# Keys and values of three heads projected tile by tile as the tokens arrive, the pool mixer beside the last three heads, scores in two halves of 64 rows

## The diff under test

- The token stage has new weights beside it: wk3 and wv3, the key and value columns of heads 0 to 2, loaded at the start. Two tiles behind the turned tokens TensorE projects keys and values of the three heads for each tile (kv_new, 384 columns), and one tile later turns the keys (k_new_turned). Tiles whose rows are outputs go through the stage buffers kst, ScalarE, GpSimd and a store; the others directly. The sample and meta tiles come first. The token buffers are three instead of four.
- Four slots hold keys and values (kv01, kv23). Beside head h TensorE projects the queries of head h + 1 and, up to head 4, the keys and values of head h + 3. Beside heads 5, 6 and 7 it computes mixer blocks 0 to 2, 3 to 5 and 6 to 7; VectorE's trailing means are fillers too. The mixer stage of its own is gone, and before head 0 only its queries are projected.
- The queries stand unpadded in QT. Every score matmul becomes two, one for each map, with 64 rows and half as many columns, into two banks; the layout of the exponentials follows.
- The barriers between token stage and the following one (e_act, e_dve) are gone. The residual hres is loaded in parts: four slots after the last mixer projection, the other five tiles after the last mixer result.

The diff, cut to its core:

```diff
+NKV = 3
...
+def _mixer(blocks):
+    def main(j):
+        return [(("um", j, 0, 0), 4096), (("um", j, 0, 1), 4096), (("um", j, 1, 0), 4096), (("um", j, 1, 1), 4096), (("um", j, 2, 1), 4096)]
+    def sums(j):
+        return [(("us", j), 500)] + [(("pl", j, st), 1500) for st in range(j // 2 + 2)]
+    def result(g):
+        return [(("uo", g, dc, t), 1024 if t < 2 else 256) for dc in range(2) for t in range(3)]
+    out, late = [], []
+    for j in blocks:
+        out += main(j) + late
+        late = (result(j // 2 - 1) if j % 2 == 0 and j else []) + sums(j)
+    return out, late
+def _beside(h):
+    if h < 0:
+        return _queries(0)
+    rest = _queries(h + 1) if h < 7 else []
+    if h < 8 - NKV:
+        return rest + _keys_values(h + NKV)
+    blocks = {5: (0, 1, 2), 6: (3, 4, 5), 7: (6, 7)}
+    late = _mixer(blocks[h - 1])[1] if h > 5 else []
+    main, own = _mixer(blocks[h])
+    if h == 7:
+        own += [(("pad",), 9000), (("pad",), 9000)] + [(("uo", 3, dc, t), 500) for dc in range(2) for t in range(3)]
+        return main[:5] + late + main[5:] + own
+    return rest + late + main
...
+SLICES = [("q", 0)]
+for _h in range(8):
+    SLICES += [("q", _h + 1)] if _h < 7 else []
+    SLICES += [("k", _h + NKV), ("v", _h + NKV)] if _h < 8 - NKV else [("u", _j) for _j in {5: (0, 1, 2), 6: (3, 4, 5), 7: (6, 7)}[_h]]
+SLICE_AT = {x: i for i, x in enumerate(SLICES)}
+TILES = [(17, R_SAMP, 128), (16, R_META, 16)] + [(i, 128 * i, 128) for i in range(16)]
+NT = len(TILES)
+STORED = [i for i, x in enumerate(TILES) if x[0] >= 16 or x[0] % 2 == 1]
...
+    kv01 = sb("kv01", [128, 2, 4608], BF16, 3 * K)
+    NXS = 3
+    xs = [sb("xs0", [128, D], F32, 21 * K), sb("xs1", [128, D], F32, 29 * K)]
...
+    kv23 = sb("kv23", [128, 2, 4608], BF16)
...
+    wk3 = sb("wk3", [128, 16, 384], BF16)
+    wv3 = sb("wv3", [128, 16, 384], BF16)
+    xs.append(sb("xs2", [128, D], F32))
+    xb = [sb(f"xb{i}", [128, D], BF16) for i in range(2)]
...
-        pe.wait_ge(e_act, 1)
-        pe.wait_ge(e_dve, 1)
-        r0[0] = 0
...
+        def kv_new(n):
+            i, r0_, R = TILES[n]
+            src = x_home(i)
+            for half in range(2):
+                pe.wait_ge(*gone[("xt", n, half)])
+            for key, w, d_ in (("nk", wk3, d_wk), ("nv", wv3, d_wv)):
+                b, v = take((key, n), ring(8))
                 wait_all(v)
                 for c in range(16):
+                    if n == 0 and c % 8 == 0:
+                        pe.wait_ge(d_[c // 8], 16)
+                    mm = pe.matmul(bkf(b)[0:R, 0:384], lhsT=src[:, c, :], rhs=w[:, c, :], start=(c == 0), stop=(c == 15))
                 mm.then_inc(full[b], 1)
+        def k_new_turned(n):
+            i, r0_, R = TILES[n]
+            if n in STORED:
+                pe.wait_ge(s_cast, CASTS[2 * STORED.index(n) + 1])
+            else:
+                pe.wait_ge(*gone[("nk", n)])
+            b, v = take(("nt2", n), ring(8))
             wait_all(v)
+            for x in range(3):
+                mm = pe.transpose(bkb(b)[:, 128 * x:128 * x + R], Kb3[n % 3][0:R, x, :], ident_b[0:R, 0:R])
             mm.then_inc(full[b], 1)
...
+        for n in range(NT + 3):
+            if n < NT:
+                x_turned(n)
+            if n == 1:
+                tables()
+            if 2 <= n < NT + 2:
+                kv_new(n - 2)
+            if n >= 3:
+                k_new_turned(n - 3)
...
+        def block(lab):
+            _, j, t, part = lab
+            wi = SLICE_AT[("u", j)]
+            if t == 0 and part == 0:
+                pe.wait_ge(d_w[wi % NW], 16 * (wi // NW + 1))
+            b = filler(lab[:3]) if part == 0 or t == 2 else fill_bank[lab[:3]]
+            src, c0, n = ((xO, 0, 512), (xO, 512, 512), (xHS, 0, 256))[t]
+            for c in (range(8 * part, 8 * part + 8) if t < 2 else range(16)):
+                mm = pe.matmul(bkf(b)[:, 0:n], lhsT=wsl[wi % NW][:, c, :], rhs=src[:, c, c0:c0 + n], start=(c == 0), stop=(c == 15))
+            if part == 1:
+                mm.then_inc(full[b], 1)
...
             if u[0] == "p":
                 p, i = u[1], u[2]
                 for sl in range(2):
-                    mm = pe.matmul(area[:, 512 * sl:512 * sl + 512], lhsT=kt[:, 128 * (2 * i + sl):128 * (2 * i + sl) + 128], rhs=q2[:, 2 * p:2 * p + 2, :, :], start=True, stop=True)
+                    k0 = 128 * (2 * i + sl)
+                    for m in range(2):
+                        mm = pe.matmul(area[:, m, 256 * sl:256 * sl + 256], lhsT=kt[rows[m], k0:k0 + 128], rhs=qt[rows[m], 256 * p:256 * p + 256], start=True, stop=True)
...
-                    mm = pe.matmul(area[:, 128 * c:128 * c + 128], lhsT=kcT[s][:, k0:k0 + 128], rhs=q2[:, 8, :, 64 * s:64 * s + 64], start=True, stop=True)
+                    for m in range(2):
+                        mm = pe.matmul(area[:, m, 64 * c:64 * c + 64], lhsT=kcT[s][rows[m], k0:k0 + 128], rhs=qt[rows[m], 1024 + 64 * s:1088 + 64 * s], start=True, stop=True)
...
+        for dc in range(2):
+            for t in range(3):
+                pe.wait_ge(*gone[("uo", 3, dc, t)])
...
+        def kv_out(n):
+            i, r0_, R = TILES[n]
+            if n in STORED:
+                for x, key in enumerate(("nk", "nv")):
+                    b, nf = use[(key, n)]
+                    act.wait_ge(full[b], nf)
+                    st = staged(2 * STORED.index(n) + x, 1)
+                    act.copy(out=st[0:R, 0:3, :].rearrange("p a b -> p (a b)"), in_=bkf(b)[0:R, 0:384]).then_inc(free[b], 1)
+            else:
+                b, nf = use[("nk", n)]
+                act.wait_ge(full[b], nf)
+                act.copy(out=Kb3[n % 3][0:R, :, :].rearrange("p a b -> p (a b)"), in_=bkf(b)[0:R, 0:384]).then_inc(free[b], 1)
+        for n in range(NT + 3):
+            if n < NT:
+                i, r0_, R = TILES[n]
+                cc = C_SSQ + 3 * n
+                act.wait_ge(d_xs[n % NXS], 16 * (n // NXS + 1))
+                act.activation(out=junk[0:R, :], in_=xs[n % NXS][0:R, :], func=AF.Square, accum_out=cols[0:R, cc:cc + 1]).then_inc(s_sq, 1)
+                act.wait_ge(s_sq, n + 1)
+                act.activation(out=cols[0:R, cc + 1:cc + 2], in_=cols[0:R, cc:cc + 1], func=AF.Sqrt, bias=cols[0:R, C_EPS:C_EPS + 1], scale=1.0 / D).then_inc(s_rt, 1)
+            if 1 <= n <= NT:
+                evac_xt(n - 1)
+            if n >= 3:
+                kv_out(n - 3)
...
-            act.copy(out=Q2[g % 2][0:64, t0:t0 + nt, 0, :], in_=src[0:64])
-            act.copy(out=Q2[g % 2][64:128, t0:t0 + nt, 1, :], in_=src[64:128]).then_inc(free[b], 1)
+            c0, n = TB[grp]
+            act.copy(out=QT[g % 2][:, c0:c0 + n], in_=bkf(b)[:, 0:n]).then_inc(free[b], 1)
...
+        def v_new_out(n):
+            i, r0_, R = TILES[n]
+            b, nf = use[("nv", n)]
             dve.wait_ge(full[b], nf)
-            if j >= 2:
-                dve.wait_ge(d_pst[j % 2], 16 * (j // 2))
-            dve.tensor_copy(out=pst[j % 2][:, :], in_=bkf(b)[0:16, 0:384]).then_inc(free[b], 1)
-            cur = u
-            if j:
-                dve.wait_ge(s_p, j)
-            for st in range(g + 1):
-                sh = 1 << st
-                nxt = utmp[st % 2]
-                mark(dve.tensor_tensor(out=nxt[:, sh:UW], in0=cur[:, sh:UW], in1=cur[:, 0:UW - sh], op=ALU.add))
-                cur = nxt
-            if g:
-                b, nf = use[("uo", g - 1, 1, 2)]
-                dve.wait_ge(full[b], nf)
-            dve.scalar_tensor_tensor(out=pbuf[cc][:, 16:UW], in0=cur[:, 16:UW], scalar=1.0 / WIN[g], in1=u[:, 16:UW], op0=ALU.mult, op1=ALU.subtract).then_inc(s_p, 1)
+            dve.tensor_copy(out=values_pair(i, R), in_=bkf(b)[0:R, 0:256].rearrange("p (a d) -> p a d", d=128))
+            dve.tensor_copy(out=values_of(2)[0:R, i, 0:128], in_=bkf(b)[0:R, 256:384]).then_inc(free[b], 1)
+        def k_new_out(n):
+            i, r0_, R = TILES[n]
+            c0 = 128 * i if i < 17 else 2064
+            b, nf = use[("nt2", n)]
+            dve.wait_ge(full[b], nf)
+            src = bkb(b)[:, 0:384].rearrange("p (a r) -> p a r", r=128)
+            dve.tensor_copy(out=kv01[:, :, c0:c0 + R], in_=src[:, 0:2, 0:R])
+            dve.tensor_copy(out=keys_of(2)[:, c0:c0 + R], in_=src[:, 2, 0:R]).then_inc(free[b], 1)
...
+        def pooled(j, st):
+            g, cc = j // 2, j % 2
+            u = ubuf[j % 3]
+            cur = utmp[(st - 1) % 2] if st else u
+            if st == 0 and j:
+                dve.wait_ge(s_p, j)
+            if st <= g:
+                sh = 1 << st
+                mark(dve.tensor_tensor(out=utmp[st % 2][:, sh:UW], in0=cur[:, sh:UW], in1=cur[:, 0:UW - sh], op=ALU.add))
+            else:
+                if g:
+                    b, nf = use[("uo", g - 1, 1, 2)]
+                    dve.wait_ge(full[b], nf)
+                dve.scalar_tensor_tensor(out=pbuf[cc][:, 16:UW], in0=cur[:, 16:UW], scalar=1.0 / WIN[g], in1=u[:, 16:UW], op0=ALU.mult, op1=ALU.subtract).then_inc(s_p, 1)
...
```

(136 more changed lines are left out.)

481 lines of the change are left out of this document (229 added, 252 removed).

## What the kernel has to compute

```python
u, q, k, v = _project(h, g_mix, w_in)      # _rmsnorm(h, g_mix) @ w_in [2048 x 4096], split in four
a = _pool_mixer(u, w_pool, pool_scale)     # trailing means (windows 2, 4, 8, 16) minus u, 256x256 maps
b = _diff_attention(q, k, v, bias, ...)    # 8 heads, two softmax maps of 64 dimensions per head:
    # logits = einsum('bqhmd,bkhmd->bhmqk', q, k2) * ATT_SCALE + bias ; a = softmax(logits)
    # wts = a[:, :, 0] - lam * a[:, :, 1] ; o = rmsnorm(wts @ v) * (1 - lambda_init)
h = h + concat([a, b]) @ w_out             # [2048 x 2048]
h = _swiglu(h, g_ffn, w_gate, w_up, w_down)# D_FF = 5632
y = _rmsnorm(h, g_final)
# outputs: y, and the new rows of k, v and of the pool state
```

## The kernel as it stood

| what | us |
|---|---|
| median of 3 runs | 2143.4 |
| the three runs | 2141.34 to 2147.89 |
| the profiled execution, its own time | 2141.6 |
| its span on the slowest core (core 6) | 2140.5 |
| spans of the 8 cores | 2119.5 to 2140.5 |
| TensorE busy in the span | 1877.5 (88%) |
| VectorE, ScalarE, GpSimd busy | 776.7, 481.2, 192.1 |

### Profiler output for the unedited kernel

The page is one execution under the profiler, slowest core; times in us unless marked ns, Lnnn a source line. Parts: engine busy times, 40 slices in busy tenths (PEclk is TensorE's granted clock), DMA queues, the critical chain, the costliest instruction groups (busy, mean ns, idle before and its releaser), DMA issues.

```text
span 2140.5 us, 38056 instructions; the slowest of 8 cores (2119.5 to 2140.5 us)
## 1 busy us (share of the span) xinstructions
PE 1877.5 (88%) x14834; PEld 1152.6 (54%) x15016; DVE 776.7 (36%) x1522; ACT 481.2 (22%) x764; POOL 192.1 (9%) x242
## 2 busy tenths in 40 slices
PE   1458599999999997698699999999999999999995
PEld 1334277677667766587645454544444454545442
DVE  2733422443344343322511414152332515143258
ACT  2722124444444444300510000000000000000004
POOL 0010111211121111100000000000000000000000
PEclk9999799999999998899799999999999999999998
DMA  6754384764666455695063554355355345435204
GB/s 165 240 52 47 33 96 57 82 72 51 78 70 66 62 65 152 124 144 67 1 118 45 74 79 60 59 79 67 53 79 79 47 73 79 57 63 79 40 1 177
DMA packets 278198, 167.77 MB, mean 78 GB/s; under 512 B 137905, under 2 KB 266929, under 8 KB 273144
## 3 DMA queue, kind: packets, MB, share of 16 engines
q0 software_dynamic: 248368, 114.06, 42.9%
q1 hardware_dynamic: 29656, 51.26, 7.8%
HBM read 257.89 MB, written 21.45 MB: 130 GB/s over the span
## 4 chain that ended last, share of the span: by engine, by line
PE 80%; DVE 7%; issue 4%; DMA 4%; ACT 4%; DVEq 0%; another core or an unknown queue 0%; SPq 0%; ACTq 0%; POOLq 0%
PE score L696 16%; PE score L699 16%; PE bank L715 14%; PE bank L515 8%; PE bank L666 3%; PE score L666 3%; PE bank L499 3%; PE bank L598 3%; PE score L561 2%; DMA xs<-xin 2%; PE score L430 2%; PE bank L489 2%; PE bank L430 2%; PE bank L625 1%; DVE hres L1197 1%
## 5 line engine op out<-in xcount | busy, mean ns | idle before, releaser
L696 PE MATMUL score<-n2T,wgu 128*128 128x512 bf16 (+1 forms) x2078 | 362.2, 325 | 5.0 <-issue 1.9
L699 PE MATMUL score<-n2T,wgu 128*128 128x512 bf16 (+1 forms) x2068 | 362.3, 325 | 2.3
L715 PE MATMUL bank<-wd,actT 128*128 128x512 bf16 x1551 | 342.5, 379 | 12.8 <-DVE hres L1197 7.3
L1173 DVE TENSOR_TENSOR actT<-score,sgt 128x512 bf16<-128x512 f32 x132 | 73.7, 558 | 620.5 <-ACT sgt L891 620.5
L1197 DVE TENSOR_TENSOR hres<-bank,hres 128x512 f32<-128x512 f32 x396 | 271.3, 691 | 69.8 <-PE bank L715 69.1
L696 PEld LDWEIGHTS score<-n2T,wgu 128*128 128x128 bf16 x2112 | 178.5, 98 | 175.1 <-issue 3.8
L699 PEld LDWEIGHTS score<-n2T,wgu 128*128 128x128 bf16 x2112 | 178.9, 98 | 166.2
L891 ACT ACTIVATE sgt<-score 128x512 f32<-128x512 f32 x132 | 64.7, 490 | 903.1 <-PE score L699 903.1
L715 PEld LDWEIGHTS bank<-wd,actT 128*128 128x128 bf16 x1584 | 153.8, 98 | 198.4 <-issue 14.9
L837 ACT ACTIVATE pt<-score,cols 128x1024 bf16<-128x1024 f32 x128 | 141.5, 1113 | 212.0 <-PE score L561 115.1
L515 PE MATMUL bank<-w,xO 128*128 128x128 bf16 x2048 | 128.4, 219 | 9.4 <-ACT kst L811 6.6
(11 more groups left out here) (222 smaller groups left out, 1727.5 us busy)
## 6 DMA issues: line engine op xcount, KB each, us to landing
wgu<-w_gate POOLq DMA_DIRECT2D x22, 1024.0 KB, 9.4
wgu<-w_up POOLq DMA_DIRECT2D x22, 1024.0 KB, 13.6
wd<-w_down POOLq DMA_DIRECT2D x11, 2048.0 KB, 12.8
xs<-xin SPq DMA_DIRECT2D x17, 1024.0 KB, 7.8
w<-w_in POOLq DMA_DIRECT2D x32, 512.0 KB, 7.7
y<-hres SPq DMA_DIRECT2D x9, 1024.0 KB, 3.9
ktm<-ck POOLq DMA_DIRECT2D x16, 512.0 KB, 7.0
vc<-cv POOLq DMA_DIRECT2D x16, 512.0 KB, 9.9
```

What stands on the lines that cost most here:

```text
L696: mm = pe.matmul(bkf(bA)[:, 0:n], lhsT=wgu[pair % 2][:, c, 0, sub * 128:(sub + 1) * 128], rhs=n2T[:, c, c0:c0 + n], start=(c == 0), stop=( ...
L699: mm = pe.matmul(bkf(bB)[:, 0:n], lhsT=wgu[pair % 2][:, c, 1, sub * 128:(sub + 1) * 128], rhs=n2T[:, c, c0:c0 + n], start=(c == 0), stop=( ...
L715: mm = pe.matmul(bkf(b), lhsT=actT[g % 2][:, i, tt * 128:(tt + 1) * 128], rhs=wd[g % 2][:, i, cb * 512:(cb + 1) * 512], start=(i == 0), st ...
L1173: dve.tensor_tensor(out=actT[g % 2][:, i, c0:c0 + n], in0=bkf(b)[:, 0:n], in1=sgt[k[0] % 2][:, 0:n], op=ALU.mult).then_inc(free[b], 1)
```

## Timing with the edit

Change in run time: -3.3%.

The changed kernel takes 2074.69 us (median of 4 runs, before 2143.91): a ratio of 0.9667 with a 95% interval of 0.9636 to 0.9699, some 69 to 71 us less. The forecast was 2020 us, with a range of 1978 to 2060 us: the direction is right, the time lies above the range.

The account below looks back on a forecast made before the run. Before head 0 loads and waits between engines were taken to bound the kernel, within the heads TensorE. 2143 - 125 + 7 + 8 - 10 = 2023 us, less 3 for clock dips: 2020 us, range 1978 to 2060.

Parts of the forecast that it names:

- Head 0 was to start 125 us earlier: Before head 0: token stage ends near 170 us, head 0 starts near 180 us instead of about 305, 125 us less.
- The three heads' keys and values were to hide under the loads: Token stage: keys and values of three heads go under token loads; matmuls 104 us, transposes and turned keys some 25 more.
- The mixer was to lengthen head 7 by about 7 us: Heads 5 to 7: mixer replaces three heads' projections; its two last blocks with their results lengthen head 7 by about 7 us.
- The scores in halves were to save 10 us: Score matmuls: overlapping halves save up to half of 67.1 us, against twice the instructions; counted as 10 us.
- The residual loaded late was to cost 8 us: After the last mixer result: loading the residual's second half only then delays the output projection by about 8 us.
- Fewer clock dips were to save 3 us: Whole kernel: fewer clock dips, estimated at 3 us less.
- The rival that was named: Token stage: hand-overs take 14 us a tile instead of 7, adding about 120 us, ending near 2150; chance of slower 0.03.

## Review

### Why the prediction missed its range

The main cause of the gain is what the prediction said: the keys and values of three heads and the mixer no longer stand in line ahead of head 0. Its output is scaled at 278.4 us instead of 383.7, 105 us earlier. The forecast of 2020 us missed by some 55 us for two reasons. 37 us were given back in heads 6 and 7, where the mixer now stands; VectorE's trailing sums are shown to be 17 of them. And head 0's output came 20 us later than counted, since other loads held up the token tiles; that is shown too, as with these loads moved it came 20 us earlier.

- Head 0 was to start 125 us earlier, at 180 us instead of 305, with the token stage over at 170 us: the right mechanism, mis-sized. Its first scores start at 194 us instead of 304, 110 us earlier, and up to its output it takes 5 us more than before, so that the output comes 105 us earlier. The start was met (the first key and value matmul at 42 us, as forecast), and in the end a token tile took 6.3 us, not 7: at 125.3, 131.6 and 137.8 us such tiles follow each other in the chain. But up to 110 us only the first six tiles were done, and the stage ended at 185 us. A token tile issued at 73.9 us was under way for 30.2 us, beside the 2176 KB write of the bias table into scratch and two weight slices of 512 KB, and TensorE waited 14.0 us for it. The term had priced the key and value weights only, and not what else runs on the same DMA engines. With these loads issued after the seventh stored tile, and the same bytes, the first scores started at 175 us, the output of head 0 at 258.1 us, 126 us earlier than in the kernel before, and the ratio to the kernel before went from 0.9667 to 0.9583. That is the missing part of this term, within the 3 us by which this mark differs between runs with the same token stage (278.4 to 281.7 us). By the Trainium skill (DMA: Bandwidth & Descriptors, Rules for kernel authors) a transfer whose outermost dimension has fewer than 16 entries is confined to at most so many engines; the scratch write has 8 outermost, and it took 39.7 us for 2176 KB where a token tile of 1024 KB took 8.3 in the median. No run here shows on which engines it ran.
- The three heads' keys and values were to hide under the loads, but their 104 us and 25 more of turning were also what the stage's end at 170 us was counted from. They hide in part. With 2 of 16 of their matmuls left, 82 us of work less by estimate, the kernel got 29 us faster. So up to some 50 of 82 us cost nothing there; the granted clock fell to 0.67 and 0.72 from 75 to 125 us in that run, so that the run may show less than they cost.
- The mixer was to lengthen head 7 by about 7 us and to take the place of other work in heads 5 and 6: this is the step that failed most. Head 5 did stay (73.6 us against 75.4), head 6 grew by 12.7 us and head 7 by 24.6: 37.3 us for 7. The prediction gave no working for the 7 us and no price for VectorE at all; it had looked at the heads of the kernel before from 500 to 600 us only, where TensorE is busy in 95 of 100 us; in the last head it is busy in 32.9 of 55. The trailing sums moved too, and each is a VectorE instruction of 1.5 us in front of the bias additions and evictions on which the units wait; VectorE's work rose from 29.7 to 42.9 us in head 6 and from 23.9 to 46.5 us in head 7. With the sums cut from 1312 to 64 columns head 7 fell from 79.7 to 67.7 us and head 6 from 88.5 to 83.4, and the ratio from 0.9667 to 0.9589. That is 17 of the 37 us. With 2 of 16 mixer matmuls instead, heads 6 and 7 lost only 5.2 us together; with both edits, 23.5. The rest is 13 us in head 7, and its cause stays open; with both edits TensorE is still busy there for 48.4 us where it was for 32.9 before.
- The scores in halves were to save 10 us: the size was right. Alone in the kernel before they gave a ratio of 0.9955, 10 us. The grounds were half of the story, and the agreement is in part luck: the 67.1 us from which the term was taken are those of the pairs of key slots, and these save next to nothing. Such a pair takes 0.32 us instead of 0.44, and the matmuls ahead of it are followed 0.10 us later. The units with the meta keys save 0.10 us each, net. The overlap and the delay agree with the Trainium skill (TensorEngine Tiling (Array Packing), Key Properties), by which tiles run in parallel and a change of the tiling mode drains TensorE; that the drain is what the 0.10 us on the way in are is an inference.
- The residual loaded late was to cost 8 us: measured +6.1 us from the last head's output to the end. In that stretch TensorE waits 13.7 us for the first output weights where it waited 10.3 before, and VectorE waits 10.8 us for the residual's load. No run separated this load from the rest of the stretch.
- Fewer clock dips were to save 3 us: nothing shows that. The mean granted clock of the profiled cores is 0.965 to 0.971 against 0.968 to 0.974 before; the dips of the mixer stage moved into heads 6 and 7 (0.94 and 0.85) and the token stage (0.80 and 0.73).

The rival that was named, hand-overs between the engines of 14 us per token tile, did not happen: 6.3 us.

By terms: -105 for -125, +37 for +7, +6 for +8, and -8 over heads 1 to 5, where most of the split of the scores lies, for -13 with the clock. That makes 53 us between the -70 of the two traces and the -123 that was counted.

### What to carry to other kernels

When work of several engines is moved beside another stage, price it on each engine there, in its order and not by its sum: VectorE instructions of 1.5 us cost a head 12 us, although VectorE was idle in over 40% of it, while leaving out seven eighths of the projections' matmuls gave the two heads only 5 us. When compute is put under loads, list everything else that shares the DMA engines in that stretch; here moving one scratch write and two weight slices by some 70 us gave 18 us. Idle time of TensorE in a stage that waits for short exchanges between engines is no room for filler unless the other engines of the exchange have room too.

### What the runs showed of the hardware

- Less work for TensorE is paid back in part by its clock: with the mixer's projections cut to an eighth the granted clock in heads 5, 6 and 7 was 0.82, 0.74 and 0.72 (0.98, 0.94 and 0.85 with them). In head 5 the projections' busy time fell by 23 us and TensorE's by 16; the kernel won 10 us, though between 574 and 817 us the projections were busy for 19 us instead of 79. How much of the difference is the clock's was not separated. Here an experiment that removed matmuls priced them too low.
- Matmuls of 64 rows on the two halves of the array overlap (0.32 us for four of 256 columns, 0.44 for two of 128 rows and 512 columns), and behind a group of eight 128-row matmuls they start about 0.10 us later than scores of 128 rows did (0.55 us instead of 0.45). Behind sixteen matmuls with weights of 64 columns nothing of the kind shows (1.03 us to the scores before, 1.04 after). The net gain was 0.02 us for a pair of key slots and 0.10 us for two slots with the meta keys.
- A token tile of 1024 KB lands in 8.3 us in the median, but took 30.2 beside a 2176 KB broadcast write that itself took 39.7 and two weight slices. Of the tiles issued from 60 to 110 us the median was 19.5 us beside them and 6.5 us without.
